# Sampled expert rows gathered in two parts, with low halves divided anew between GpSimd and VectorE

## What was changed

Of slots 2 to 31 (30 of the 32), the first 5 of the 16 pieces are gathered during the first product, into five staging buffers that lie where the gelu and gate blocks of the second product come later, and are stored in DRAM. In the second product ScalarE's queue brings them back with one plain DMA for each slot, and GpSimd gathers the other 11 pieces. For this, VectorE makes the low halves of units 3 and 7 of each of blocks 5 to 12 (in whose place GpSimd gathers 5 pieces), and of all 24 units of blocks 13 to 15. The indices are computed ahead of the gate steps. VectorE's low halves of the second product and its additions of slots go in steps of 512 columns. The sum over the slots is moved ahead of the last super, and the sample's transposes into the last super's matmuls. The stores, the moves of the last lines and bookkeeping aside, the diff is:

```diff
-LOW_DVE = 8
+SHARED = (3, 7)
+LATE = BEFORE + WITH
+LOW_LATE = 2 * len(SHARED) * WITH
+LOW_V = LOW_LATE + 2 * 8 * (BLOCKS - LATE)
 SLOTS = PH * TOPK // 4
 RING = 2
+KEPT = 5
+STAGES = 5
+def kept_stage(y):
+    return y % 2 if y < 2 * WITH else (y - 2 * WITH + 2) % STAGES
+def kept_uses(stage, before=SLOTS - RING):
+    return sum(kept_stage(y) == stage for y in range(before))
+def kept_use(y):
+    return kept_uses(kept_stage(y), y)
 def added_at(k):
-    return k if k < RING else int(1.98 * (k - 1) + 0.6)
+    return max(k, 2 * k - 1)
...
+        rows_dram = nc.dram_tensor("sample_pieces", (SLOTS - RING, P, KEPT * P), F32, kind="Internal").ap()
...
-        tail = D + SLOTS * ROWS + 4 * SLOTS
+        tail = D + 4 * SLOTS
...
+        STAGE = [carve(o_st + (2304 if n < 3 else 6656) + KEPT * P * (n % 3), KEPT * P)[0] for n in range(STAGES)]
...
+        def shared_low(i, j, back=0):
+            if j in SHARED:
+                return lo_dve, 2 * len(SHARED) * i + 2 * SHARED.index(j)
+            mine = [n for n in range(8) if n not in SHARED]
+            return lo_ready, 2 * (UNIT0["peer_u"] + 8 * BEFORE) + 2 * len(mine) * i + 2 * mine.index(j) + 2 * back
...
-            stream(peer_u, UNIT0["peer_u"], (BLOCKS - 1) * 8)
+            u0 = UNIT0["peer_u"]
+            stream(peer_u, u0, 8 * BEFORE)
+            def load_u(u, j, low, mark):
+                for h in range(2):
+                    sp.wait_ge(low, mark + h + 1)
+                    sp.dma_start(raw[:, j % 2, h * HU:h * HU + HU], peer_u[u, :, h * HU:h * HU + HU])\
+                        .then_inc(loaded[2 * (j % 2) + h], 16)
+            def keep(y, stage, uses):
+                sp.wait_ge(pieces_in[stage], 16 * KEPT * uses)
+                sp.dma_start(rows_dram[y].rearrange("a p n -> p (a n)"), STAGE[stage]).then_inc(pieces_kept[stage], 16)
+            def load_shared(i, j):
+                b = i - (j < 2)
+                load_u(8 * (BEFORE + i) + j, j, *shared_low(b, (j - 2) % 8))
+            load_u(8 * BEFORE, 0, *shared_low(0, 0, -2))
+            load_u(8 * BEFORE + 1, 1, lo_ready, 2 * (u0 + 8 * BEFORE - 1))
+            for j in range(2, 8):
+                load_shared(0, j)
+            with sp.Fori(1, WITH) as i:
+                for j in range(8):
+                    if j in (1, 5):
+                        keep(bass.ds(2 * i - 2 + j // 4, 1), j // 4, i)
+                    load_shared(i, j)
...
+            def keep_late(m):
+                for y in range(2 * WITH - 2, SLOTS - RING):
+                    if m == (4 * (y - 2 * WITH) + 9 if y < 2 * WITH else y - 2 * WITH + 5):
+                        keep(slice(y, y + 1), kept_stage(y), kept_use(y) + 1)
+            for m in range(8 * (BLOCKS - 1 - LATE)):
+                keep_late(m)
+                load_u(8 * LATE + m, m, *(shared_low(WITH - 1, 6 + m) if m < 2 else (lo_dve, LOW_LATE + 2 * m - 4)))
...
-            with pool.Fori(FIRST_UNITS // 2, (UNIT0["peer_v"] - LOW_DVE) // 2) as i:
+            with pool.Fori(FIRST_UNITS // 2, (UNIT0["peer_u"] + 8 * BEFORE) // 2) as i:
...
+            def gather_pieces(y):
+                stage, used = kept_stage(y), kept_use(y)
+                if used:
+                    pool.wait_ge(pieces_kept[stage], 16 * used)
+                for r in range(KEPT):
+                    pool.indirect_dma_start(STAGE[stage][:, r * P:r * P + P], None, v_rows,
+                                            bass.IndirectOffsetOnAxis(ap=VIDX[:, RING + y, r:r + 1], axis=0))\
+                        .then_inc(pieces_in[stage], 16)
             def gather_rows(k):
                 n = k % RING
-                for r in range(ROWS):
+                for r in range(0 if k < RING else KEPT, ROWS):
...
+            for i in range(WITH):
+                for j in range(8):
+                    unit = UNIT0["peer_u"] + 8 * (BEFORE + i) + j
+                    if j in SHARED:
+                        gather_pieces(2 * i + SHARED.index(j))
+                    else:
+                        for h in range(2):
+                            lower_half(j % 2, h, 2 * unit + h + 1)
+            for y in range(2 * WITH, SLOTS - RING):
+                gather_pieces(y)
+            pool.wait_ge(sample_set, 1)
...
+            def load_kept(k):
+                act.wait_ge(slot_used, k - RING + 2)
+                if k == RING:
+                    for n in range(STAGES):
+                        act.wait_ge(pieces_kept[n], 16 * kept_uses(n))
+                act.dma_start(VROWS[:, k % RING, 0:KEPT * P], rows_dram[k - RING]).then_inc(kept_in[k % RING], 16)
             for u in range(1, 2 * SUPERS):
+                for k in range(RING, SLOTS):
+                    if u == 2 * added_at(k - RING) + 6:
+                        load_kept(k)
...
+            for r in range(ROWS):
+                last = ve.tensor_scalar(VIDX[:, :, r], E1, float((r // 2) * P * KT + 8 * (r % 2)), None, ALU.add)
+            link(last)
+            ve.sem_inc(rows_named, 1)
...
+            def lower_shared(i, j):
+                if j in SHARED:
+                    lower(UNIT0["peer_u"] + 8 * (BEFORE + i) + j, wh, wl, j % 2)
...
-                    lower(UNIT0["peer_v"] + 2 * n + j, WH[n % 2], WL[n % 2], j)
+                    for h in range(2):
+                        ve.wait_ge(hi_ready, 2 * (UNIT0["peer_v"] + 2 * n + j) + h + 1)
+                        for s in (slice(h * HU, h * HU + HU // 2), slice(h * HU + HU // 2, h * HU + HU)):
+                            last = ve.tensor_tensor(WL[n % 2][:, j, s], raw[:, j, s],
+                                                    WH[n % 2][:, j, s].bitcast(F32), ALU.subtract)
+                        last.then_inc(lo_dve, 1)
             def add_slot(k):
                 b = k % RING
-                ve.wait_ge(row_in[b], 16 * ROWS * (k // RING + 1))
-                ve.wait_ge(gelu_in[b], 16 * (k // RING + 1))
+                ve.wait_ge(row_in[b], 16 * (ROWS + 1 + (ROWS - KEPT + 1) * (k // RING)))
+                if k >= RING:
+                    ve.wait_ge(kept_in[b], 16 * (k // RING))
                 link(ve.tensor_tensor(GATED[:, b:b + 1], GELU[:, k:k + 1], EG[:, k:k + 1], ALU.mult))
                 ve.wait_ge(slot_used, k + 1)
-                ve.scalar_tensor_tensor(out=ACC, in0=VROWS[:, b, :], scalar=GATED[:, b:b + 1], in1=ACC,
-                                        op0=ALU.mult, op1=ALU.add).then_inc(slot_used, 1)
+                for c in range(0, D, 512):
+                    last = ve.scalar_tensor_tensor(out=ACC[:, c:c + 512], in0=VROWS[:, b, c:c + 512],
+                                                   scalar=GATED[:, b:b + 1], in1=ACC[:, c:c + 512],
+                                                   op0=ALU.mult, op1=ALU.add)
+                last.then_inc(slot_used, 1)
+            other = VROWS[:, 0, :]
+            def sum_slots():
+                ve.wait_ge(slot_used, SLOTS + 1)
+                link(ve.tensor_copy(other[0:64], ACC[64:128]))
+                link(ve.tensor_tensor(ACC[0:64], ACC[0:64], other[0:64], ALU.add))
+                link(ve.tensor_copy(other[0:NS], ACC[NS:2 * NS]))
+                link(ve.tensor_tensor(ACC[0:NS], ACC[0:NS], other[0:NS], ALU.add))
+                for c in range(COL_BANKS):
+                    last = row_stats(ve, NS, 0, c, ACC[0:NS, 512 * c:512 * c + 512])
+                link(last)
+                row_variance(ve, link, NS, 0)
+            lower(UNIT0["peer_u"] + 8 * LATE, wh, wl, 0)
...
+            for m in range(1, 8 * (BLOCKS - LATE)):
+                lower(UNIT0["peer_u"] + 8 * LATE + m, wh, wl, m % 2)
+                j = m - 8 * (BLOCKS - 1 - LATE)
...
+                if n == SUPERS - 2:
+                    sum_slots()
...
-                    u_unit(8 * (BEFORE + i), j)
+                    u_unit(8 * (BEFORE + i), j, low=shared_low(i, j))
...
+            with pe.Fori(0, BLOCKS - LATE) as i:
                 for j in range(8):
-                    u_unit(8 * i, j)
-            for j in range(8):
-                u_unit(8 * (BLOCKS - 1), j, low=(lo_dve, 2 * j))
+                    u_unit(8 * (LATE + i), j, low=(lo_dve, LOW_LATE + 16 * i + 2 * j))
...
-            pe.wait_ge(z_sample, 1)
-            pe.wait_ge(bank0_free, 1)
-            for e in range(KT):
-                last = pe.transpose(y_bank(0, 0)[:, e * NS:e * NS + NS], VROWS[0:NS, 0, e * P:e * P + P], ident[0:NS, 0:NS])
-            last.then_inc(ys_turned, 1)
             for e in range(8):
+                if e == 2:
+                    pe.wait_ge(z_sample, 1)
+                    pe.wait_ge(bank0_free, 1)
+                    for q in range(KT):
+                        last = pe.transpose(y_bank(0, 0)[:, q * NS:q * NS + NS], VROWS[0:NS, 0, q * P:q * P + P],
+                                            ident[0:NS, 0:NS])
+                    last.then_inc(ys_turned, 1)
```

(52 more changed lines are left out.)

## The program it belongs to

```python
idx = i1 * N_KEYS + i2                              # 16 of 16384 experts for each of 8 heads
gate = softmax(cs)
a = einsum('cd,chkd->chk', xc, peer_u[idx])
act = gelu(a) * gate
out = einsum('chk,chkd->cd', act, peer_v[idx])      # rows of 2048 numbers
y = layer_norm(ALPHA * h + out)
```

## The kernel as it stood

| what | value |
|---|---|
| time, median of 3 runs (lowest to highest) | 2367.67 us (2364.01 to 2370.99) |
| the profiled execution's own time; its span | 2367.09 us; 2365.3 us |
| PE busy | 2251.6 us, 95% of the span |
| DVE busy | 1406.6 us, 59% |
| ACT busy | 888.8 us, 38% |
| POOL busy | 1695.6 us, 72% |
| mean DMA rate | 206 GB/s |
| chain that ended last | PE 59%, POOL 27%, issue 7%, DVE 6% |

### Its profile

The page is one execution under the profiler, slowest core; times in us unless marked ns, Lnnn a source line. Parts: engine busy times, 40 slices in busy tenths (PEclk is TensorE's granted clock), DMA queues, the critical chain, the costliest instruction groups (busy, mean ns, idle before and its releaser), DMA issues.

```text
span 2365.3 us, 40741 instructions
## 1 busy us (share of the span) xinstructions
PE 2251.6 (95%) x14567; PEld 2094.1 (89%) x14567; DVE 1406.6 (59%) x2436; ACT 888.8 (38%) x1101; POOL 1695.6 (72%) x968
## 2 busy tenths in 40 slices
PE   9999999999999999999999999988898889887887
PEld 9999999999999999999999999876777777776676
DVE  3974654446489966565566403566565666556656
ACT  5444543345444443333333333423333233332322
POOL 4876677776677777676776677488888888788870
PEclk9999999999999999999999999999999999999899
DMA  7554346654455555666666668766777667766762
GB/s 246 171 196 150 133 159 203 216 169 150 144 177 191 187 194 181 208 208 218 218 220 215 212 199 304 240 222 233 245 256 248 219 237 250 241 219 229 249 204 90
DMA packets 159654, 487.75 MB, mean 206 GB/s; under 512 B 23600, under 2 KB 48432, under 8 KB 159024
## 3 DMA queue, kind: packets, MB, share of 16 engines
q1 hardware_dynamic: 120016, 414.32, 52.8%
q10 hardware_dynamic: 22152, 38.83, 4.4%
q0 software_dynamic: 17408, 33.61, 4.4%
HBM read 447.87 MB, written 41.19 MB: 207 GB/s over the span
## 4 chain that ended last, share of the span: by engine, by line
PE 59%; POOL 27%; issue 7%; DVE 6%; DMA 1%; ACT 0%; POOLq 0%; ACTq 0%; SPq 0%; DVEq 0%
POOL sample_rows L746 26%; PE ps L1565 18%; PE ps L1566 18%; PE ps L1571 18%; PE ps L1853 1%; POOL F L751 1%; DVE F L1071 1%; PE ps L1606 1%; DVE F L1072 1%; PE ps L1779 1%; DMA raw<-in_peer_v 0%; PE ps L1798 0%; DVE b_lo L1085 0%; PE ps L1613 0%; DVE R L1100 0%
## 5 line engine op out<-in xcount | busy, mean ns | idle before, releaser
L727 POOL TENSOR_TENSOR w_lo<-raw,w_hi 128x1024 fp32r<-128x1024 f32 x420 | 1014.6, 2439 | 419.4 <-ACT w_hi L780 386.8
L1565 PE MATMUL ps<-a_hi,w_hi 128*128 128x288 f32 x3072 | 826.3, 295 | 0.0
L1566 PE MATMUL ps<-a_lo,w_hi 128*128 128x288 f32 x3072 | 823.9, 294 | 0.0
L746 POOL DMA_INDIRECT sample_rows<-in_peer_v,F x512 | 650.0, 1270 | 164.3 <-issue 155.4
L1565 PEld LDWEIGHTS ps<-a_hi,w_hi 128*128 128x128 f32 x3072 | 578.1, 188 | 2.4 <-issue 2.2
L1566 PEld LDWEIGHTS ps<-a_lo,w_hi 128*128 128x128 f32 x3072 | 577.9, 188 | 0.1
L780 ACT ACTIVATE w_hi<-raw 128x1024 fp32r<-128x1024 f32 x436 | 437.2, 1052 | 153.8 <-PE ps L1571 127.0
L1571 PE MATMUL ps<-a_hi,w_lo 128*128 128x288 f32 x3072 | 467.1, 294 | 0.0
L1571 PEld LDWEIGHTS ps<-a_hi,w_lo 128*128 128x128 f32 x3072 | 424.7, 188 | 0.0
L1882 PE MATMUL ps<-w_hi,b_hi 128*128 128x512 f32 x512 | 223.7, 437 | 95.0 <-DVE b_lo L1438 95.0
L1004 ACT ACTIVATE w_hi_more<-raw 128x1024 fp32r<-128x1024 f32 x128 | 135.3, 1060 | 404.9 <-DMA raw<-in_peer_v 388.1
(11 more groups left out here) (279 smaller groups left out, 2713.2 us busy)
## 6 DMA issues: line engine op xcount, KB each, us to landing
raw<-in_peer_u SPq DMA_DIRECT2D x256, 512.0 KB, 3.9
raw<-in_peer_v SPq DMA_DIRECT2D x256, 512.0 KB, 6.1
raw<-in_w_in SPq DMA_DIRECT2D x96, 512.0 KB, 3.6
gelu_scratch<-F ACTq DMA_DIRECT2D x32, 576.0 KB, 5.5
F<-gelu_scratch SPq DMA_DIRECT2D x32, 576.0 KB, 7.5
raw<-in_w_out SPq DMA_DIRECT2D x32, 512.0 KB, 3.6
raw<-in_w_query SPq DMA_DIRECT2D x32, 512.0 KB, 3.6
gate_scratch<-g_stage ACTq DMA_DIRECT2D x32, 512.0 KB, 5.8
```

Source lines behind the costliest of these rows:

```text
L727: pool.tensor_tensor(wl[:, j, s], raw[:, j, s], wh[:, j, s].bitcast(F32), ALU.subtract).then_inc(lo_ready, 1)
L746: pool.indirect_dma_start(VROWS[:, n, r * P:r * P + P], None, v_rows, bass.IndirectOffsetOnAxis(ap=VIDX[:, k, r:r + 1], axis=0))\
L1565: pe.matmul(out, w, mh(k), start=(n == 0), stop=False)
L1566: pe.matmul(out, w, ml(k), start=False, stop=False)
```

## Timing with the edit

Run time went down by 5.7%.

| | before | after |
|---|---|---|
| time, median of 8 runs | 2365.99 us (2362.48 to 2370.99) | 2231.85 us (2230.93 to 2233.46) |
| ratio to before, 95% interval | | 0.9432 (0.9422 to 0.9443) |
| span of the profiled execution | 2365.3 us | 2230.2 us |
| PE busy | 2251.6 us, 95% | 2215.3 us, 99% |
| POOL busy | 1695.6 us, 72% | 1479.3 us, 66% |

The account below looks back on a forecast made before the run. It took GpSimd's gathers to pace the second product, and TensorE with late weights after the change: 2367.7 - 113 (supers) - 5 (tail) + 5 (first-product stalls) = 2255 us, 8 times in 10 between 2218 and 2310.

Parts of the forecast that it names:

- The present pace: Second expert product: GpSimd sets it, 1.61 us a DMA, 17 DMAs or 27 us a slot, 13.5 us a super.
- 12 DMAs in a slot: Second product: GpSimd would need 19.3 us a slot, 9.7 us a super, and fall behind TensorE.
- TensorE's own pace: Second product: 10.9 us a super, from 88 matmuls in an undisturbed 20 us at clock 1.00.
- Late weights: Second product: DMA engines 0.87 busy at 10.9 us a super, so weights arriving late would hold it at 11.4 us.
- The gain of 1.9 us a super over 60 supers: Second product: about 60 supers at a mean of 13.3 us would go to 11.4 us, giving 113 us.
- Stalls of 5 us in the first product: First product: the moved gathers fit, but VectorE's low halves queue behind gate steps that wait for TensorE; 5 us allowed.
- 5 us from the shorter tail: Kernel's end: with the slots' sum moved ahead of the last super, the tail may give 5 us.
- The steps of VectorE: VectorE's smaller steps would cost it well under a microsecond a super, in time that it has.

## Looking back

### Why the prediction was right, and which of its terms were off

The main cause of the 134 us is the one that was forecast: in the second expert product GpSimd issued 17 DMAs for each slot of sampled rows back to back, and this paced TensorE; the change takes five of the 17 out. With five left out of the kernel before and nothing else changed, it took 2232.6 us against 2231.9 for the whole change and 2367.8 for the kernel before. With the whole change but one piece moved in place of five it took 2338.4 us. The forecast of 2255 us within 2218 to 2310 held the time; it was 23 us too slow. Of these, about 18 us are the second product, which gained more than forecast, and 7 us the first product, where stalls of 5 us were allowed for and TensorE was 2 us ahead; 3 us go the other way in the tail, and some 2 us lie in the time of the kernel before, 2367.7 us in the forecast's three runs and 2366.0 in eight. The 5 us taken off for the tail and the 5 us added for stalls cancelled in the forecast, and neither was there. Term by term:

- The present pace, 13.5 us a super and set by GpSimd at 1.61 us a DMA: right. Over the whole second product the mean is a little lower, 13.2 us, near the 13.3 of the forecast; its first 200 us (1500 to 1700) have 758 matmuls, where the next have 710 and 715.
- That with 12 DMAs in a slot GpSimd needs less time than TensorE (9.7 us a super) and no longer paces: right. It issues one in 1.44 us (156.8 us for 109 in 200 us), so a slot takes it 17.3 us and not the 19.3 of the forecast. It now waits 44.3 us in 200 for VectorE to free a buffer, and VectorE waits 0.0 us for slots where it waited 45.2.
- TensorE's own pace, put at 10.9 us a super from 88 matmuls in 20 us: mis-sized. A window counts an instruction that straddles either edge, which is one or two too many in 88. Consecutive matmuls start 0.23 us apart, and the 863 in 200 us give 11.1 us.
- Late weights that hold TensorE at 11.4 us, since the DMA engines would be 0.87 busy: this step failed. At 0.81 busy and 280 GB/s the weights came in time: TensorE sat idle for nothing in the line of its high matmuls and ran at 11.1 us. This cost of about 0.3 us a super, over 60 supers some 18 us, is most of the miss. The estimate scaled the whole DMA share with the pace, and it had no row that showed TensorE late for weights while GpSimd did not pace it. The kernel before had a stretch that spoke against it: from 1500 to 1520 us TensorE was busy without a break with the DMA engines 0.93 busy.
- The gain of 1.9 us a super over 60 supers, 113 us (60 x 1.9 is 114): mis-sized by the 11.4 us above. It was 2.1 us a super over 62.7 supers, 131 us.
- Stalls of 5 us in the first product, for low halves queued behind gate steps: none. TensorE is busy 200 of 200 us there, with 1529 matmuls where it had 1528, and VectorE's wait for those low halves' inputs (66.4 us in 650) is slack. The second product even starts 2.2 us earlier, but not by the new division of the low halves: with five gathers left out and the old division it starts 2.0 us earlier, with VectorE's steps of 512 alone 1.8 us earlier.
- 5 us from the shorter tail: this step failed too. The tail is 1.9 us shorter (36.4 us from the last high matmul of super 62 to the end, where it was 38.3), but with five gathers left out and the old order of the tail it is 36.4 us as well, so the new order gave nothing that shows. The transposes of the sample still wait for VectorE, 3.2 us where it was 5.3, and 3.8 us with the old order and five gathers left out.
- The steps of VectorE, taken as a small cost in idle time: right for the changed kernel, which took 2232.4 us with them undone. Put alone into the kernel before, they made it 0.35% slower (1.0019 to 1.0050); why is not shown.

The prediction had one part of the gain hidden in its pace. TensorE's idle time fell from 2365.3 - 2251.6 = 113.7 us to 2230.2 - 2215.3 = 14.9 us, which is 99 us. The other 36 us are busy time, 2251.6 against 2215.3 us for the same 14567 matmuls. Those are matmuls at half clock behind a stall, and nearly all lie in the high matmuls of every second super, those that use the tile w_hi: the stalls fall ahead of them. In the kernel before they were:

```profile
L1882 PE MATMUL ps<-w_hi,b_hi 128*128 128x512 f32 x512 | 223.7, 437 | 95.0 <-DVE b_lo L1438 95.0
...
L1883 PE MATMUL ps<-w_hi,b_lo 128*128 128x512 f32 x512 | 219.9, 429 | 0.0
```

The same ones in the kernel after:

```profile
L2016 PE MATMUL ps<-w_hi,b_lo 128*128 128x512 f32 x512 | 202.0, 395 | 0.0
L2015 PE MATMUL ps<-w_hi,b_hi 128*128 128x512 f32 x512 | 201.6, 394 | 0.0
```

In the kernel before, TensorE's timeline at a block's first super (start, duration, idle time before) and the windows around it (length, then busy us and counts, the clock third from last) show it:

```profile
2189.73 0.79 PE L1882 MATMUL ps<-w_hi,b_hi 128*128 128x512 f32 x1 [6.72 <-DVE b_lo L1438]
...
2190.74 0.63 PE L1882 MATMUL ps<-w_hi,b_hi 128*128 128x512 f32 x1
2191.17 0.63 PE L1883 MATMUL ps<-w_hi,b_lo 128*128 128x512 f32 x1
...
2194.90 0.40 PE L1882 MATMUL ps<-w_hi,b_hi 128*128 128x512 f32 x1
2195.13 0.40 PE L1883 MATMUL ps<-w_hi,b_lo 128*128 128x512 f32 x1
```

```profile
2190.00:2195.00 5.00, 5.00 (x13) 3.90 (x14) 1.95 (x2) 1.06 (x1) 4.24 (x3) 0.52 0.81 232
2195.00:2200.00 5.00, 5.00 (x24) 4.04 (x22) 2.23 (x2) 2.12 (x2) 3.94 (x4) 1.00 1.01 379
```

After 6.72 us of idle time the matmuls start 0.43 us apart at a granted clock near 0.5, the 1.2 GHz level, and from 2194.9 us on 0.23 us apart at 1.00, the 2.4 GHz level. Twelve matmuls, each 0.2 us longer, are over 2 us on top of a wait of 6.7. The Trainium skill's page "TensorE: Matmul & The Clock Gate" (Part 1, The HAM clock gate) says that the array's clock is 1.2 GHz when it has been idle and 2.4 GHz once it has been busy. The trace agrees with the two levels, 0.43 and 0.23 us between starts.

### What to carry to other kernels

When an engine issues without a wait and another engine waits for its product once for each item, divide the item's issue time by the work that it goes with; if that is the measured pace, fewer issues help, until the next engine's own pace takes over. Take that next pace from the spacing of consecutive instructions and not from counts in short windows, and do not add a cost for a busy resource that no row shows anyone waiting for. When a wait is taken from TensorE, add what its clock loses after each stall, which here was over a third of the idle time itself (36 us to 99).

### What the runs showed of the hardware

An indirect DMA of 128 rows of 512 bytes held GpSimd for 0.94 us when VectorE was quiet, and for up to 5.5 and 6.2 us under a series of VectorE's instructions that read two tensors from SBUF. A stretch of the kernel before shows both the quiet length and gathers of about 2 us, on GpSimd and then VectorE:

```profile
1778.94 0.94 POOL L746 DMA_INDIRECT sample_rows<-in_peer_v,F  x1 [0.30 <-issue]
1780.19 0.94 POOL L746 DMA_INDIRECT sample_rows<-in_peer_v,F  x1 [0.30 <-issue]
1781.44 2.19 POOL L746 DMA_INDIRECT sample_rows<-in_peer_v,F  x1 [0.31 <-issue]
1783.93 1.96 POOL L746 DMA_INDIRECT sample_rows<-in_peer_v,F  x1 [0.30 <-issue]
1786.20 1.97 POOL L746 DMA_INDIRECT sample_rows<-in_peer_v,F  x1 [0.31 <-issue]
```

```profile
1780.26 0.16 DVE L1459 TENSOR_TENSOR F<-F 128x1 f32<-128x1 f32 x1 [6.64 <-DMA F<-gelu_scratch,F]
1780.45 2.35 DVE L1461 SCALAR_TENSOR_TENSOR F<-sample_rows,F 128x2048 f32<-128x2048 f32 x1
1782.72 4.62 DVE L1446 TENSOR_TENSOR w_lo<-raw,w_hi 128x1024 fp32r<-128x1024 f32 x4
```

VectorE had been idle for 6.64 us up to 1780.26 us, the time of the first gather shown and of the four DMAs ahead of it, all of 0.94 us. The three gathers of about 2 us fall under five long instructions of VectorE. The mean of 1.31 us is thus 0.37 us over the quiet one, 6.3 us of a slot's 27. With VectorE's instructions cut into steps of 512 columns, only the way in which the delay was dealt out changed: one DMA of 5.51 us in place of three of about 2, at nearly the same mean (1298 ns over the second product, against 1289).

The Trainium skill's page "GPSIMD Engine Reference" (1. Specifications) states that GpSimd's SBUF interfaces are shared with VectorE, with contention for VectorE's instructions with two SBUF inputs. The overlaps agree with this in part. The gather at 1780.19 us took 0.94 us though the addition of a slot, which reads two tensors, began 0.26 us into it, and in the kernel with steps of 512 one of 1.01 us ran beside such additions. No run here took such an instruction away to show it as the cause.
